# Scan outputs built in PSUM, and the next chunk's off-diagonal and state products ahead of this chunk's diagonal product

**Trace summary.** How to read it: one execution, slowest core, us unless ns; L and a number is a source line. 1 busy time by engine, 2 the same in 40 slices (tenths; PEclk the granted TensorE clock), 3 DMA queues, 4 the chain that set the end, 5 groups by cost and what they waited for, 6 DMA issues and landing times.

```text
span 888.9 us, 17243 instructions; the slowest of 8 cores (882.6 to 888.9 us)
## 1 busy us (share of the span) xinstructions
PE 794.3 (89%) x5682; PEld 429.1 (48%) x5682; DVE 573.2 (64%) x904; ACT 572.0 (64%) x1023; POOL 243.7 (27%) x265
## 2 busy tenths in 40 slices
PE   3889999999876899999999999999986689999994
PEld 0334455444544566664444445543553456665441
DVE  1488777765789456544857577767478846554486
ACT  3682487745489899993432148765458889998342
POOL 0010000057698100005710000006769710000570
PEclk9899999999979799999999999999989899999997
DMA  7993203200000593008970220320000079200055
GB/s 193 297 209 47 37 1 42 36 25 1 1 1 2 116 230 131 3 1 146 246 160 2 36 36 1 42 36 23 1 1 1 2 150 250 78 1 2 3 188 190
DMA packets 46240, 66.05 MB, mean 74 GB/s; under 512 B 5286, under 2 KB 23258, under 8 KB 46138
## 3 DMA queue, kind: packets, MB, share of 16 engines
q1 hardware_dynamic: 27290, 47.71, 18.1%
q0 software_dynamic: 18000, 16.89, 13.9%
q10 hardware_dynamic: 864, 0.35, 0.2%
HBM read 64.74 MB, written 17.45 MB: 92 GB/s over the span
## 4 chain that ended last, share of the span: by engine, by line
PE 70%; DVE 9%; ACT 8%; issue 6%; POOL 2%; DMA 2%; SPq 2%; DVEq 0%; ACTq 0%; POOLq 0%
PE psa L397 24%; PE psa L760 12%; PE psa L695 9%; PE psa L715 5%; PE psa L649 4%; PE psa L509 4%; DMA xT_sb<-xT 2%; PE psa L678 2%; PE psa L421 2%; ACT xn_sb L887 1%; SPq L1491 1%; PE psa L683 1%; DVE xn_sb L1241 1%; PE psa L492 1%; POOL xT_sb L1403 1%
## 5 line engine op out<-in xcount | busy, mean ns | idle before, releaser
L397 PE MATMUL psa<-xn_sb,ring 128*128 128x512 bf16 (+1 forms) x1112 | 248.0, 379 | 1.9 <-ACT scr_sb L837 1.9
L397 PEld LDWEIGHTS psa<-xn_sb,ring 128*128 128x128 bf16 (+1 forms) x1112 | 107.7, 98 | 129.6 <-issue 8.9
L887 ACT ACTIVATE xn_sb<-psa 128x1024 bf16<-128x1024 f32 (+2 forms) x160 | 138.2, 894 | 9.0 <-PE psa L698 3.6
L1334 POOL DMA_DIRECT2D ring<-w_in x12 | 10.7, 894 | 398.0 <-PE psa L397 243.3
L1078 DVE SCALAR_TENSOR_TENSOR scr_sb<-scr_sb,vec_sb 128x1024 f32<-128x1024 f32 x72 | 92.1, 1284 | 26.3 <-ACT scr_sb L837 21.0
L791 ACT ACTIVATE xn_sb<-xT_sb 128x512 bf16<-128x512 f32 x96 | 58.7, 627 | 76.9 <-DVE xT_sb L1298 69.8
L887 ACT ACTIVATE ring<-psa 128x1024 bf16<-128x1024 f32 (+1 forms) x80 | 71.5, 894 | 6.1 <-PE psa L695 3.0
L695 PE MATMUL psa<-xn_sb,scr_sb 128*128 128x512 bf16 (+1 forms) x240 | 67.8, 364 | 3.1 <-DVE xn_sb L1241 1.1
L695 PE MATMUL psa<-xn_sb,ring 128*128 128x512 bf16 (+1 forms) x240 | 64.3, 346 | 4.2 <-DVE xn_sb L1241 1.7
L1298 DVE TENSOR_TENSOR xT_sb<-xT_sb,psa 128x512 f32<-128x512 f32 x64 | 43.4, 683 | 36.6 <-PE psa L760 36.6
L1035 DVE SCALAR_TENSOR_TENSOR xn_sb<-xT_sb,vec_sb,scr_sb 128x512 bf16<-128x512 f32 x64 | 45.6, 774 | 30.3 <-ACT scr_sb L800 30.1
(11 more groups left out here) (190 smaller groups left out, 1502.6 us busy)
## 6 DMA issues: line engine op xcount, KB each, us to landing
xT_sb<-xT SPq DMA_DIRECT2D x64, 256.0 KB, 13.5
x1T<-xT_sb SPq DMA_DIRECT2D x32, 256.0 KB, 9.0
xT_sb<-x1T SPq DMA_DIRECT2D x32, 256.0 KB, 15.1
outT<-xT_sb SPq DMA_DIRECT2D x32, 256.0 KB, 2.9
yT_sb<-w_in SPq DMA_DIRECT2D x8, 512.0 KB, 16.0
ring<-w_in POOLq DMA_DIRECT2D x4, 1024.0 KB, 17.5
ring<-w_in POOLq DMA_DIRECT2D x4, 768.0 KB, 8.7
ring<-w_out POOLq DMA_DIRECT2D x2, 1024.0 KB, 20.3
```

The source lines that it names most:

```text
L397: ins = pe.matmul(ps[psi][0:m, :], lhsT=W(s, kc, c0, m), rhs=XN(tb, kc), start=kc == 0, stop=kc == 7)
L887: act.activation(out=PT(p)[:, 0:w], in_=psa[:, scores_in(p):scores_in(p) + w], func=AF.Exp, scale=scale).then_inc(*p_act.did(l, p))
```

**Starting point.**

- time, median of 3 (lowest to highest): 890.06 us (889.24 to 890.45)
- profiled execution: time; span of its slowest core: 890.47 us; 888.9 us
- busy over the span: PE, DVE, ACT, POOL: 89%, 64%, 64%, 27%
- scan of layer 0, 236.10 to 250.00 us: PE, DVE, ACT, POOL busy; granted clock: 10.23, 12.63, 11.03, 11.15 us of 13.90; 0.75
- 250.00 to 264.00 us: 9.92, 11.98, 12.24, 13.12 us of 14.00; 0.81
- 264.00 to 289.50 us: 16.51, 22.91, 23.26, 21.23 us of 25.50; 0.90
- start of L1142 of chunks 1, 5, 9, 13: 239.02, 252.51, 266.17, 279.61 us
- four decay products of a chunk, first start to last end, at full and at half clock: 0.82 us (from 249.18), 1.47 us (from 242.67)

**Reference program.**

```python
def ssd_chunked(xh, dt, a, bh, ch):
    ...
    scores = jnp.einsum('bclhn,bcshn->bhcls', cc, bc) * segsum_exp(a_cs)
    y_diag = jnp.einsum('bhcls,bcshp->bclhp', scores, xd)
    decay_states = jnp.exp(a_cs[..., -1:] - a_cs)
    states = jnp.einsum('bclhn,bhcl,bclhp->bchpn', bc, decay_states, xd)
    chunk_decay = jnp.exp(a_cs[..., -1])

    def step(carry, inp):
        st, dec = inp
        return carry * dec[..., None, None] + st, carry
    ...
    y_off = jnp.einsum('bclhn,bchpn,bhcl->bclhp', cc, prev, jnp.exp(a_cs))
    return (y_diag + y_off).reshape(b, s, h, p)

def ssd_branch(...):
    ...
    y = ssd_chunked(xh, dt, a, bh, ch) + xh * d_skip.astype(f32)[:, None]
    y = y.reshape(b, s, D_SSD).astype(s_x.dtype)
    g = (y * jax.nn.silu(s_z)).reshape(b, s, SSD_GROUPS, D_SSD // SSD_GROUPS)
    g = rmsnorm(g, norm_g.reshape(SSD_GROUPS, D_SSD // SSD_GROUPS), SSD_NORM_EPS)
```

**Patch.** The off-diagonal product of chunk c is written to bank 6 or 5 in turn. VectorE scales it in place there, and the diagonal product of TensorE is accumulated on top of it, in the same bank. VectorE then adds the bank to XS, in place of its old sum; the addition on GpSimd (L1403) and the two SBUF buffers of y are no longer there. On TensorE the order within a chunk becomes: off-diagonal and state product of c+1, diagonal product of c, group scores of c+2, decay arguments of c+2, transpose of c-3. The diagonal product waits for the scaling of its own chunk. On VectorE MT of chunk c+1 is made ahead of the last sum of chunk c.

```diff
--- before.py
+++ after.py
@@ -248,8 +248,6 @@
         def BK(c):
             return yT[:, 5 * S_LEN + c * 256:5 * S_LEN + (c + 1) * 256]
 
-        Y = [MY["y0"], MY["y1"]]
-
         def XD(c):
 
             return scaled(c, 0)
@@ -542,30 +540,30 @@
                 ins.then_inc(*y_turn.did(l, c))
 
             def ssd(l):
-                def chunk(c):
-                    i = c % 2
+                def state(c):
                     on.wait_ge(*xd_ok.at(l, c, "xdd"))
-                    on.wait_ge(*xd_ok.at(l, c, "xd"))
                     on.wait_ge(*(y_dve.at(l, c - 1, "S") if c else cz_act.at(l, 12)))
                     for g in range(2):
                         ins = pe.matmul(ps[7][:, g * 192:(g + 1) * 192], lhsT=BK(c)[:, g * 128:(g + 1) * 128],
                                         rhs=XDD(c)[:, g * 192:(g + 1) * 192], start=True, stop=True)
                     ins.then_inc(*ssd_mm.did(l, c, "S"))
-                    if c >= 1:
-                        on.wait_ge(*y_dve.at(l, c - 1, "y1" if c >= 2 else "Sb"))
-                        if c == 1:
-                            on.wait_ge(*cz_act.at(l, 14))
-                        for g in range(2):
-                            ins = pe.matmul(ps[5][:, g * 192:(g + 1) * 192], lhsT=CT(g, c * 128),
-                                            rhs=Sb[:, g * 192:(g + 1) * 192], start=True, stop=True)
-                        ins.then_inc(*ssd_mm.did(l, c, "off"))
-                    if c + 1 < 16:
-                        group_scores(l, c + 1)
+
+                def off(c):
+                    on.wait_ge(*y_dve.at(l, c - 1, "Sb"))
+                    on.wait_ge(*(y_dve.at(l, c - 2, "y2") if c >= 2 else cz_act.at(l, 14)))
+                    for g in range(2):
+                        ins = pe.matmul(ps[6 - c % 2][:, g * 192:(g + 1) * 192], lhsT=CT(g, c * 128),
+                                        rhs=Sb[:, g * 192:(g + 1) * 192], start=g == 0, stop=False, skip_group_check=True)
+                    ins.then_inc(*ssd_mm.did(l, c, "off"))
+
+                def diag(c):
+                    i = c % 2
+                    on.wait_ge(*xd_ok.at(l, c, "xd"))
                     on.wait_ge(*mt_ok.at(l, c))
-                    on.wait_ge(*(prep_ok.at(l, *preps[5]) if c == 0 else y_dve.at(l, c - 1, "y2")))
+                    on.wait_ge(*(prep_ok.at(l, *preps[5]) if c == 0 else y_dve.at(l, c, "y1")))
                     for h in range(6):
-                        ins = pe.matmul(ps[6][:, h * 64:(h + 1) * 64], lhsT=MY["MT%d" % i][:, h * 128:(h + 1) * 128],
-                                        rhs=XD(c)[:, h * 64:(h + 1) * 64], start=True, stop=True)
+                        ins = pe.matmul(ps[6 - i][:, h * 64:(h + 1) * 64], lhsT=MY["MT%d" % i][:, h * 128:(h + 1) * 128],
+                                        rhs=XD(c)[:, h * 64:(h + 1) * 64], start=c == 0 and h == 0, stop=True, skip_group_check=True)
                     ins.then_inc(*ssd_mm.did(l, c, "diag"))
 
                 def values(kt):
@@ -577,7 +575,14 @@
                     if c == 0:
                         on.wait_ge(*cz_act.at(l, 11))
                         decays(l, 2)
-                    chunk(c)
+                        state(0)
+                        group_scores(l, 1)
+                    if c + 1 < 16:
+                        off(c + 1)
+                        state(c + 1)
+                    diag(c)
+                    if c + 2 < 16:
+                        group_scores(l, c + 2)
                     if 1 <= c < 14:
                         decays(l, c + 2)
                     if c >= 3:
@@ -1131,7 +1136,7 @@
                 h6 = lambda t: t.rearrange("p (h q) -> p h q", h=6)
 
                 for c in range(16):
-                    y = Y[c % 2]
+                    y = ps[6 - c % 2][:, 0:384]
                     on.wait_ge(*ssd_mm.at(l, c, "S"))
                     if c == 0:
                         dve.tensor_copy(out=Sb, in_=ps[7][:, 0:384]).then_inc(*y_dve.did(l, c, "Sb"))
@@ -1141,23 +1146,16 @@
                         if c < 15:
                             dve.tensor_tensor(out=Sb, in0=Sf, in1=ps[7][:, 0:384], op=ALU.add).then_inc(*y_dve.did(l, c, "Sb"))
                         dve.tensor_tensor(out=Sf, in0=Sf, in1=ps[7][:, 0:384], op=ALU.add).then_inc(*y_dve.did(l, c, "S"))
-                        if c >= 3:
-                            on.wait_ge(*g_ok.at(l, c - 2, "y"))
-                        dve.tensor_tensor(out=h6(y), in0=h6(ps[5][:, 0:384]), in1=b6(SM["ecs"], c),
-                                          op=ALU.mult).then_inc(*y_dve.did(l, c, "y1"))
+                        dve.tensor_tensor(out=h6(y), in0=h6(y), in1=b6(SM["ecs"], c), op=ALU.mult).then_inc(*y_dve.did(l, c, "y1"))
                     else:
                         dve.tensor_copy(out=Sf, in_=ps[7][:, 0:384]).then_inc(*y_dve.did(l, c, "S"))
+                    if c + 1 < 16:
+                        decayed(l, c + 1)
                     if c - 4 in by_vector:
                         out(l, c - 4)
                     on.wait_ge(*ssd_mm.at(l, c, "diag"))
-                    if c >= 1:
-                        on.wait_ge(*y_dve.at(l, c, "y1"))
-                        dve.tensor_tensor(out=y, in0=y, in1=ps[6][:, 0:384], op=ALU.add).then_inc(*y_dve.did(l, c, "y2"))
-                    else:
-                        on.wait_ge(*t_ok.at(l, c))
-                        dve.tensor_tensor(out=XS(c), in0=XS(c), in1=ps[6][:, 0:384], op=ALU.add).then_inc(*y_dve.did(l, c, "y2"))
-                    if c + 1 < 16:
-                        decayed(l, c + 1)
+                    on.wait_ge(*t_ok.at(l, c))
+                    dve.tensor_tensor(out=XS(c), in0=XS(c), in1=y, op=ALU.add).then_inc(*y_dve.did(l, c, "y2"))
 
                 for c in (12, 13, 14):
                     out(l, c)
@@ -1399,9 +1397,6 @@
                 xdd(14)
                 def gated(c):
                     on.wait_ge(*y_dve.at(l, c, "y2"))
-                    if c >= 1:
-                        pool.tensor_tensor(out=XS(c), in0=Y[c % 2], in1=XS(c), op=ALU.add).then_inc(*g_ok.did(l, c, "y"))
-                        on.wait_ge(*g_ok.at(l, c, "y"))
                     pool.tensor_tensor(out=XS(c), in0=XS(c), in1=SZ(c), op=ALU.mult).then_inc(*g_ok.did(l, c))
 
                 for c in range(16):
```

**Forecast.** No engine alone bounded the scan; GpSimd paced the early chunks. Gains of 1 to 1.5 plus 1.0 us, less up to 0.5, made about 2 us a layer, 4 us for both: 886 us, range 880 to 892 us.

**After the run.** Slower: a run takes 1.0% more time than it did.

The change made the kernel slower. It took 900.12 us, the median of four executions from 897.88 us on, against 889.93 us (889.24 to 890.45) for the kernel before. The ratio is 1.0103, with a 95% interval of 1.0085 to 1.0121.

A forecast was written before the change was run, and what follows sets the result against it.

The forecast's parts named there:

- the circle: Later chunks: exponentials, MT, scores and decay products wait in turn, 3.75 us at half clock; costs nothing to 0.5 us a layer.
- some 2 us less: Scan of each layer: 1 to 1.5 plus 1.0 us gained, less up to 0.5 us.
- a third of the stage: Scan: this share at half clock, giving some 3.3 us a turn of waits, as much as a chunk took before.
- the strongest way to the other side: Scan: ScalarE late in chunks with copies, 14 chunks cost 0.2 us more each, 893.7 us; slower by over 0.2%: 0.24.
- GpSimd's pace: Four early chunks: removing the 1.00 us addition cuts 3.67 to perhaps 3.3 us, gaining 1 to 1.5 us a layer.
- The end of the scan: Last chunk: the removed GpSimd addition is on the path to TensorE's 1.90 us wait, gaining 1.0 us a layer.
- VectorE kept its number of operations: Scan: VectorE has as many operations after the change as before.
- waits on products: VectorE in the scan: only its waits for the products can go, some tenths of a microsecond.

**Why the prediction was wrong.**

**The main cause.** The loss comes from a circle of waits that the new order of TensorE closes. The decay products of chunk c+2 stand behind the group scores of c+2; these wait until VectorE has read the single score bank for the decayed scores (MT) of c+1, and that step needs the exponentials of c+1. With TensorE at half clock (1.2 GHz) the circle takes 3.89 us, so no chunk there can be shorter. Swapping the decay products and the group scores, and nothing else, brought the time from 900.1 to 885.7 us, 0.6% faster than the kernel before, and with the wait for the bank taken away in chunks 1 to 10 by a second bank the kernel took 887.6 us.

**The step that failed: the circle was seen, and its price was put at nothing to 0.5 us a layer.** The prediction gave a turn 3.75 us at half clock and 3.05 us at full clock, took the mean of 3.3 us, as much as a chunk took before, and so counted almost nothing. Measured were 3.89 us (4.24 and 4.52 us once each) and, at full clock, 3.20 to 3.66 us. From the first to the last MT behind it a chunk took 3.59 us on average in layer 0 of the slowest core and 3.65 us in layer 1, against 3.34 and 3.26 us in the kernel before. With the two blocks swapped the scan was 6.1 us shorter in layer 0 and 7.8 us in layer 1 (mean of the eight cores) than in the changed kernel: that is what the circle cost, where 0 to 0.5 us had been counted. The scan as a whole, its gains with it, became 3.3 and 4.7 us longer than in the kernel before, where some 2 us less had been forecast.

**The clock was taken from the kernel before.** There a third of the stage was at half clock. In the changed kernel the granted clock over the scan was 0.70 to 0.79 on all cores in layer 1 and on five in layer 0, so that 42 to 60% of those scans were at half clock. The spread of the cores also separates the two parts of the price. In layer 0 three cores of the changed kernel had 0.90 over the scan and took 58.5 to 58.6 us; the other five took 60.8 to 62.1 us. With the two blocks swapped the cores at 0.90 took 53.9 to 54.1 us in that layer. So some 4.5 us of the price in that layer are the circle at the same mean clock, and the longer half clock adds 2.3 to 3.6 us. The Trainium skill, "TensorE: Matmul & The Clock Gate", section "What's actually happening", says that the clock follows how busy TensorE has been of late. By that rule waits within each chunk prolong their own half clock. The traces agree in part: with the blocks swapped TensorE was busy 5.00 of 5 us before the full clock came back, and in the changed kernel it was at half clock with 3.05 to 4.36 us busy in 5; but there too the full clock came back at last, behind two stretches of 4.36 us, and with the sums in PSUM and the old order behind three of 3.46 us.

**ScalarE coming late.** The prediction gave this as the strongest way to the other side: ScalarE late in the chunks with copies, chunks of 3.5 us or more, 893.7 us. The chunks did come to 3.59 and 3.65 us. At full clock the reason was the one given: ScalarE waits for decay products in one chunk (0.40 us) and is then behind with its copies of a transposed chunk in the next, when the products are done 0.44 us before it gets to them. At half clock it was not late but waited for the products in every chunk (0.34 to 1.88 us); there the circle alone sets the pace.

**GpSimd's pace.** Taking the addition of 1.00 us out was to free the early chunks from 3.67 to 3.3 us. It did free GpSimd, which then waited 48.5 us for sums over the kernel (6.7 us before), but the circle of 3.89 us took its place at once. Without the circle the gain is there: with the two blocks swapped, MT of chunks 1 to 8 came 2.7 to 3.3 us apart.

**The end of the scan: a second step that failed, 1.0 us a layer that did not come.** The prediction read TensorE's wait of 1.90 us for the first probabilities and put the whole GpSimd addition on its path. But ScalarE, in front of those probabilities, worked off the norms of the last chunks one after another. Ahead of the squares of the last two chunks it had waited only 0.43 and 0.21 us for GpSimd in the kernel before:

```profile
287.23 0.55 DVE L1155 TENSOR_TENSOR scr_sb<-scr_sb,psa 128x384 f32<-128x384 f32 x1
...
287.34 0.36 ACT L906 ACTIVATE yT_sb<-xT_sb 128x192 bf16<-128x192 f32 x1 [0.43 <-POOL xT_sb L1405]
...
290.14 0.36 ACT L906 ACTIVATE yT_sb<-xT_sb 128x192 bf16<-128x192 f32 x1 [0.21 <-POOL xT_sb L1405]
```

By these waits some 0.6 us could be had in this layer, and only as long as ScalarE was not late itself. From VectorE's last sum to the first context product it was 6.42 and 6.72 us in the two layers of the kernel before, 6.83 and 6.64 us in the changed kernel, and 6.39 and 6.64 us with the two blocks swapped: at most 0.1 us was gained, and in layer 0 of the changed kernel 0.4 us was lost. In both layers of the changed kernel ScalarE came to the last squares without any wait for GpSimd, so it was the late one. With the sums in PSUM and the old order the stretch was 5.68 and 5.71 us; what made it shorter there was not traced.

**What held, and where luck came in.** VectorE kept its number of operations, and the scaling in PSUM took 0.56 us where it had taken 0.55 us into SBUF. Without the circle the rest of the change gains 5.6 us, and 885.7 us is next to the 886 us of the prediction. That nearness is luck: in layer 0 of the slowest core chunks 1 to 5 gave 1.6 us, where 1 to 1.5 us were counted, chunks 5 to 13 gave 2.2 us, where nothing was counted, and the end of the scan did not give its 1.0 us.

**What was not seen.** The in-place scaling puts the diagonal product behind VectorE. With the sums in PSUM and the old order of both engines the kernel took 904.2 us, and TensorE waited 1.53 us a chunk for the scaling at half clock. That wait was 38.6 us over the kernel; in the new order with the two blocks swapped it was 3.5 us. So the reordering does more than the some tenths of a microsecond that the prediction counted for waits on products; whether it is TensorE's part of it or VectorE's was not separated.

**What stays open.** The two scans explain 8.0 us of the 9.2 us by which the span grew (mean of the eight cores in the two profiles); the rest, outside them, was not traced further. Why cores with the same program got 0.90 in layer 0 and others 0.73 to 0.79 is not shown either, and no run held the clock fixed.

**What to carry to other kernels.**

When instructions are moved on an engine that works in order, write down for each moved block which semaphore it waits for and what now stands behind it; then follow the chain from that block back to itself. If it closes through a single buffer, its length is the least time of a turn, and it must be well under the present one at the slower clock as well. Put the block whose result has the longest way to its use in front of the one that has to wait, or give the buffer a second bank. And an idle time read at the end of a chain belongs to the last engine only: look one step further back for what that engine itself waited for.

**What the runs showed of the hardware.**

- With gaps in every chunk TensorE was granted 0.50 for 20 us in layer 0 of the changed kernel's slowest core, with 3.05 to 4.36 us busy in each 5 us; with one swap of blocks it was at 1.00 from 250 us on, after a stretch of 5.00 us busy in 5.
- The same program in the same execution had a granted clock from 0.73 to 0.90 over the same stage on different cores, and the stage took 62.1 to 58.5 us.
- VectorE scaling a bank of 128x384 in place took 0.56 us, from PSUM into SBUF 0.55 us; TensorE accumulated on top of the scaled bank.
